# The last stage of a hybrid mixer and mixture-of-experts kernel moved into the experts' block, with work on three engines, and three smaller moves

## What was changed

- The last stage is no stage of its own any more. Its code stands behind the experts' code in the same block of each engine, so no barrier lies between. Its tiles lie in buffers of the experts' weights. A semaphore that GpSimd raises after the last scatter has landed releases the loads; the gain is loaded before that.
- Of tiles 0 to 5, GpSimd multiplies the sum by the gain, and ScalarE scales the product by the root. Tiles 6 and 7 are scaled by VectorE as before.
- The first two gathers are issued in the routing stage, ahead of its barrier. The 5 matmuls of filling work in front of the experts become 2 and 32 small ones.
- In the first stage a root of a constant stands first on ScalarE, and the root of tile 0 comes right after its square.
- v is projected into banks 4 and 5 instead of 6 and 7, and waits only for the copies of q.

```diff
+                act.wait_ge(s_one, 1)
+                act.activation(one[:, 1:2], one[:, 0:1], ACT.Sqrt)
                 for half in range(2):
                     for i in range(4 * half, 4 * half + 4):
                         square(i)
-                        if i % 4:
+                        if i == 0:
+                            root(0)
+                        if i % 4 and i > 1:
                             root(i - 1)
...
-                waits(0)(pe, "raw", 4)
+                waits(0)(pe, "raw", 2)
                 waits(0)(pe, "w2", 16)
                 for n in range(KT):
-                    self.gdn_project(pe, S, wqkv, 2, 6, n)
+                    self.gdn_project(pe, S, wqkv, 2, 4, n)
...
-                        act.activation(raw[:, m, 3 + half * HALF:3 + (half + 1) * HALF], self.bank[(4, 6, 6)[m] + half][:],
+                        act.activation(raw[:, m, 3 + half * HALF:3 + (half + 1) * HALF], self.bank[(4, 6, 4)[m] + half][:],
...
-                W(pe, "raw", 6)
+                W(pe, "raw", 4)
...
-            W1(pe, "raw", 4)
+            W1(pe, "raw", 2)
...
-                pool.memset(self.xg_early[:], 0.0)
+                pool.memset(self.xg_early[:], 0.0).then_inc(S["wz"], 1)
+                pool.wait_ge(S["wz"], 3)
+                pool.wait_ge(S["lists"], 1)
+                for j in range(2):
+                    pool.tensor_copy(self.ifrom[:, j:j + 1], self.slot_from[:, j:j + 1]).then_inc(S["ix"], 1)
+                    pool.wait_ge(ST[j], 16 * (NT // 2))
+                pool.wait_ge(S["ix"], 2)
+                self.pass_gate(pool)
+                for j in range(2):
+                    self.gather(pool, self.xg_early[:, j, :], j, self.gathered[j])
...
-                for _ in range(5):
+                for _ in range(2):
                     pe.matmul(bank[7][:], self.con("ident"), self.cons[:, 0:HALF], start=True, stop=True)
+                lo, hi = slice(0, CR), slice(CR, P)
+                for pairs in (((lo, lo), (hi, hi), (lo, hi), (hi, lo)), ((lo, lo), (hi, hi), (lo, lo), (hi, hi))):
+                    for q in range(4):
+                        for r, o in pairs:
+                            pe.matmul(bank[7 if r == lo else 6][o, q * CR:(q + 1) * CR], self.con("ident")[r, 0:CR], self.cons[r, 0:CR], start=True, stop=True)
...
+        def final_sp(sp):
+            sp.dma_start(gain[:], self.i["norm_final"].partition_broadcast(P)).then_inc(S["g"], 16)
+            sp.wait_ge(S["all"], 1)
+            for i in range(NT):
+                sp.dma_start(y[i], yv[:, i, :, :]).then_inc(Y[i], 16)
...
+        def final_act(act):
+            act.activation(root[:], self.con("ones")[:, 0:1], ACT.Sqrt)
+            for i in range(NT):
+                act.wait_ge(S["b"], i + 1)
+                if i:
+                    act.wait_ge(S["ss"], i)
+                act.activation(sq[:], x2[:, i, :], ACT.Square, accum_out=ss[:, i:i + 1]).then_inc(S["ss"], 1)
+                if 0 < i <= on_pool:
+                    act.wait_ge(S["gained"], i)
+                    act.wait_ge(S["rt"], i)
+                    act.activation(y[i - 1][:, 1, :], y[i - 1][:, 0, :], ACT.Copy, scale=ss[:, i - 1:i]).then_inc(S["o_act"], 1)
+                act.wait_ge(S["rc"], i + 1)
+                act.activation(ss[:, i:i + 1], ss[:, i:i + 1], ACT.Sqrt).then_inc(S["rt"], 1)
+
+        def final_pool(pool):
+            pool.sem_inc(S["all"], 1)
+            pool.wait_ge(S["g"], 16)
+            for i in range(on_pool):
+                pool.wait_ge(S["b"], i + 1)
+                pool.tensor_tensor(y[i][:, 0, :], x2[:, i, :], gain[:], ALU.mult).then_inc(S["gained"], 1)
...
+            dve.wait_ge(S["g"], 16)
+            for i in range(NT):
+                summed(i)
+                if i:
+                    mean(i - 1)
+                if i > on_pool:
+                    scaled(i - 1)
+            mean(NT - 1)
+            scaled(NT - 1)
...
-            self.run_stage(self.final_stage)
```

More of the change, by code:

```diff
@@ L182, in norm_stage @@
             rs = self.sb(c, "x_rs", [P, NT])
+            one = self.sb(c, "x_one", [P, 2])
+            s_one = self.sem(c, "x_one_set")
             s_par, s_ident, s_con, s_ss, s_ms, s_rc, s_rs, s_xn, s_tr, s_par_t, s_par_ok = (
@@ L234, in scaled @@
                     dve.tensor_scalar(x[:, i, :], x[:, i, :], rs[:, i:i + 1], None, ALU.mult).then_inc(s_xn, 1)
+                dve.memset(one[:, 0:1], 1.0).then_inc(s_one, 1)
                 for half in range(2):
@@ L782, in gdn_pe @@
         for n in range(KT, KT + 4):
-            self.gdn_project(pe, S, t["wqkv"], 2, 6, n)
+            self.gdn_project(pe, S, t["wqkv"], 2, 4, n)
         W(pe, "qn", 1)
@@ L1666, in route_stage @@
                 "wz", "small", "wr", "prod", "x2", "ss", "ms", "rc", "rt", "h2", "turn", "turned", "log", "lg",
-                "step", "oh", "rank", "sel", "rr", "slot", "cnt")}
+                "step", "oh", "rank", "sel", "rr", "slot", "cnt", "lists", "ix")}
             ST = [self.sem(c, f"rt_stored{j}") for j in range(2)]
@@ L1913, in _ @@
                 self.slot_lists(dve, step, bank[7][:, 0:E], vs, self.slot_to[:, 0:E], self.slot_from[:, 0:E])
+                dve.sem_inc(S["lists"], 1)
     def slot_lists(self, dve, step, sums, vs, to, frm):
@@ L1920, in slot_lists, with gather @@
         step(dve.tensor_scalar(frm, to, 1, None, ALU.logical_shift_right))
+    def gather(self, pool, dst, j, sem):
+        pool.indirect_dma_start(dst, None, self.h2d, bass.IndirectOffsetOnAxis(ap=self.ifrom[:, j:j + 1], axis=0),
+                                bounds_check=T - 1, oob_is_err=False).then_inc(sem, 16)
     def load_expert(self, eng, e, w, sem):
@@ L1941, in expert_stage @@
             yo = self.wp[:].rearrange("p m k c -> p (m k c)")[:, 0:2 * D].rearrange("p (a b) -> p a b", a=2)
-            ifrom, ito = f("from", [NR], U32), f("to", [2], U32)
+            ifrom, ito = self.ifrom, f("to", [2], U32)
             names = ("turn", "ta", "tv", "gu", "si", "hid", "ht", "htc", "dn", "ya", "yv", "ix", "init")
@@ L1953, in expert_stage @@
             WL = self.w_landed
-            GA = [self.sem(c, f"ex_gathered{j}") for j in range(NR)]
+            GA = self.gathered
             SC = [self.sem(c, f"ex_scattered{j}") for j in range(2)]
             V = {n: self.sem(c, "ov_" + n) for n in names + ("w", "ga", "sc")}
+            final_sp, final_act, final_dve, final_pool = self.final_parts(c)
             block = c.enter_context(nc.Block())
@@ L1962, in gather @@
             def gather(pool, b, sem):
-                pool.indirect_dma_start(xg[b], None, self.h2d, bass.IndirectOffsetOnAxis(ap=ifrom[:, b:b + 1], axis=0),
-                                        bounds_check=T - 1, oob_is_err=False).then_inc(sem, 16)
+                self.gather(pool, xg[b], b, sem)
             def scatter(pool, b, sem):
@@ L2009, in _ @@
                 further(sp, body)
+                final_sp(sp)
             @block.gpsimd
@@ L2017, in fetch @@
                     gather(pool, j, GA[j])
[L2019 to L2024, removed]
+                pool.memset(xg_late[:], 0.0).then_inc(S["init"], 1)
+                pool.wait_ge(S["init"], 1)
+                for j in range(2, NR):
+                    fetch(j, j, j - 1)
                 def body(it):
@@ L2029, in body @@
                         e, b = it * NR + j, j % 2
-                        n = NR + 2 * e + 1
+                        n = NR + 2 * e - 1
                         if last:
-                            n = NR + 2 * NR * it + j
+                            n = NR + 2 * NR * it + j - 2
                         else:
@@ L2071, in _ @@
                 further(pool, over, lambda: pool.wait_ge(O["lists"], 1), scattered)
+                final_pool(pool)
             def pe_turn(pe, b, sem):
@@ L2186, in _ @@
                 further(act, over)
+                final_act(act)
             def dve_turned(dve, b, n, SS):
@@ L2273, in _ @@
                 further(dve, over, over_lists)
[L2276 to L2328, removed]
@@ new lines, in _, with final_parts, final_dve, summed @@
+                final_dve(dve)
+    def final_parts(self, c):
+        late = self.mixT[:].rearrange("p (a k) d -> p a k d", k=2)
+        early = self.gu_early[:].rearrange("p j a n -> p (j a n)").rearrange("p (a k d) -> p a k d", k=2, d=D)
+        y = [late[:, i, :, :] for i in range(4)] + [early[:, i, :, :] for i in range(4)]
+        gain = self.sb(c, "fin_gain", [P, D])
+        sq = self.sb(c, "fin_sq", [P, D])
+        ss = self.sb(c, "fin_ss", [P, NT])
+        root = self.sb(c, "fin_root", [P, 1])
+        x2 = self.x2
+        S = {n: self.sem(c, "fin_" + n) for n in ("all", "g", "a", "b", "ss", "ms", "rc", "rt", "o", "gained", "o_act", "out")}
+        Y = [self.sem(c, f"fin_y{i}") for i in range(NT)]
+        yv = self.yd.rearrange("(i p k) d -> p i k d", p=P, k=2)
+        on_pool = NT - 2
+        def final_sp(sp):
[4 more added lines that the diff above has]
```

(30 more changed lines are left out.)

## The computation

```python
def rms_norm(x, gain):
    xf = x.astype(jnp.float32)
    y = xf * lax.rsqrt(jnp.mean(xf * xf, axis=-1, keepdims=True) + NORM_EPS)
    return (y * gain.astype(jnp.float32)).astype(x.dtype)
...
        h = rms_norm(x, norm_mix[l])
        x = x + hybrid_mixer(h, w_in[l], w_out[l], ...)
        h = rms_norm(x, norm_ffn[l])
        x = x + hierarchical_moe(h, ...)      # 32 experts, top 2, gate * expert(h)
    return rms_norm(x, norm_final)
```

## The kernel as it stood

| what | value |
|---|---|
| time, median of 3 | 1346.96 us (1344.13 to 1347.5) |
| profiled execution, its own time | 1343.8 us |
| its span | 1341.9 us |
| TensorE busy | 1235.0 us, 92% |
| VectorE / ScalarE / GpSimd busy | 550.0 / 377.2 / 109.7 us |
| experts' stage | about 909 to 1299 us |
| last stage | 1298.9 to 1341.9 us |
| issue to landing of a scatter into `expert_rows` | 3.1 us least (the last one), 7.4 us median |
| DMA in 1290 to 1292 us | busy share 0.29 and 0.39 |
| DMA in 1292 to 1299 us | idle |
| DMA in 1318 to 1326 us | 393 to 430 GB/s |
| lists of the experts ready, by VectorE | 908.5 us |

### Profiler output for the unedited kernel

How to read it: one execution, slowest core, us unless ns; L and a number is a source line. 1 busy time by engine, 2 the same in 40 slices (tenths; PEclk the granted TensorE clock), 3 DMA queues, 4 the chain that set the end, 5 groups by cost and what they waited for, 6 DMA issues and landing times. The chain is left out here.

```text
span 1341.9 us, 22648 instructions
## 1 busy us (share of the span) xinstructions
PE 1235.0 (92%) x9275; PEld 728.3 (54%) x9275; DVE 550.0 (41%) x1092; ACT 377.2 (28%) x687; POOL 109.7 (8%) x164
## 2 busy tenths in 40 slices
PE   6999999898999999999999999998999999999930
PEld 4444756565777476575855755554554554444510
DVE  3227654444310385656856535442111111111118
ACT  4274424242222351624416221111111111111113
POOL 0000000000000010100101000002222222222100
PEclk9999999999999999999999999998999999999975
DMA  5200100003000201101105033007999988899427
GB/s 222 69 0 3 33 18 2 2 2 111 3 1 1 79 19 31 32 18 32 34 2 199 22 126 146 32 17 238 336 325 329 325 314 315 309 322 316 185 108 301
DMA packets 114163, 167.05 MB, mean 124 GB/s; under 512 B 11286, under 2 KB 96796, under 8 KB 108956
## 3 DMA queue, kind: packets, MB, share of 16 engines
q1 hardware_dynamic: 104860, 148.98, 31.9%
q0 software_dynamic: 9216, 16.80, 3.4%
HBM read 157.34 MB, written 25.18 MB: 136 GB/s over the span
## 5 line engine op out<-in xcount | busy, mean ns | idle before, releaser
L750 PE MATMUL bank<-hT_or_x,w_three 128*128 128x512 f32 x384 | 177.9, 599 | 4.1 <-ACT gdn_raw L653 2.1
L2083 PE MATMUL bank<-w_gate_up_early,lru_w_or_z 128*128 128x512 f32 x256 | 112.6, 593 | 0.7 <-ACT lru_w_or_z L2153 0.7
L2083 PE MATMUL bank<-mixT,lru_w_or_z 128*128 128x512 f32 x256 | 112.5, 592 | 0.0
L750 PEld LDWEIGHTS bank<-hT_or_x,w_three 128*128 128x128 f32 x384 | 68.9, 192 | 70.0 <-issue 66.3
L2153 ACT ACTIVATE lru_w_or_z<-bank 128x512 f32<-128x512 f32 x32 | 19.1, 597 | 270.5 <-PE bank L2075 270.5
L2228 DVE COPY ex_hid_t<-bank 128x256 f32<-128x256 f32 x32 | 13.6, 425 | 187.1 <-PE bank L2088 187.1
L1097 PE MATMUL bank<-hT_or_x,w_three 128*128 128x512 f32 x192 | 89.9, 607 | 0.0
L2083 PEld LDWEIGHTS bank<-mixT,lru_w_or_z 128*128 128x128 f32 x256 | 48.7, 190 | 61.1 <-issue 61.1
L2083 PEld LDWEIGHTS bank<-w_gate_up_early,lru_w_or_z 128*128 128x128 f32 x256 | 48.5, 190 | 61.2 <-issue 61.2
L603 POOL TENSOR_TENSOR gdn_work<-gdn_work,cons_sb 128x512 f32<-128x512 f32 x8 | 12.8, 1620 | 642.1 <-ACT gdn_work L675 642.1
L1092 PE MATMUL bank<-arena 64*64 64x64 f32 x1280 | 57.6, 221 | 5.6 <-ACT arena L1401 4.9
(11 more groups left out here) (397 smaller groups left out, 1913.2 us busy)
## 6 DMA issues: line engine op xcount, KB each, us to landing
w_gate_up_early<-moe_w_gate SPq DMA_DIRECT2D x16, 1024.0 KB, 5.7
w_gate_up_early<-moe_w_up SPq DMA_DIRECT2D x16, 1024.0 KB, 10.2
w_down_early<-moe_w_down SPq DMA_DIRECT2D x16, 1024.0 KB, 12.1
mixT<-moe_w_gate SPq DMA_DIRECT2D x16, 1024.0 KB, 5.7
mixT<-moe_w_up SPq DMA_DIRECT2D x16, 1024.0 KB, 10.3
ex_w_down<-moe_w_down SPq DMA_DIRECT2D x16, 1024.0 KB, 12.1
w_three<-w_in SPq DMA_DIRECT2D x18, 512.0 KB, 3.8
fin_y<-expert_rows SPq DMA_DIRECT2D x8, 1024.0 KB, 13.2
```

The lines of the kernel that those rows point to most:

```text
L750: ins = pe.matmul(self.bank[b0 + half][:], wqkv[:, m, kt, :], self.hT[:, kt, half * HALF:(half + 1) * HALF], start=kt == 0, stop=kt == KT - 1)
L2083: ins = pe.matmul(bank[gb][:], xt[:, b, kt, :], W[w][0][:, kt, :], start=kt == 0, stop=kt == KT - 1)
```

## Expected

The prediction took TensorE to bound the middle of the program, but not the places where the change acts. Savings of 4 + 7 + 2 + 1 + 1 = 15 us off 1347 gave 1332 us, range 1327 to 1338.

## On the chip

| | before | changed |
|---|---|---|
| time, median of 22 runs each | 1345.28 us | 1348.74 us |
| range | 1340.98 to 1348.73 | 1345.47 to 1352.33 |
| span of the profiled execution | 1341.9 us | 1349.0 us |

What follows compares the result with a forecast made beforehand.

Steps and rivals of the forecast that it cites:

- stage end between last scatter and last stage: Between last scatter and first load of the last stage: dropping barrier and semaphore clearing saves 4 us of about 6.7.
- last stage with GpSimd and ScalarE: Last stage: six of eight third passes leave VectorE, saving 7 us, as reading and writing 12.6 MB nearly binds at 30.
- start, early root: First stage: TensorE waits 5.3 us for the first scaled tile; early root and table load save 2 us.
- v in the banks of q: Projection of v: at most the 2.1 us TensorE waits for copies of k goes; 1 us taken as saved.
- early gathers: Before the experts: the first gather, at 911.08 us, moves up by 1 us, booked as 1 us saved.
- 2.56 + 0.35 = 2.9 us a tile: Last stage: VectorE's need per tile once six third passes leave it, 23.6 us in all.
- the forecast of 35.5: Last stage: its end about 35.5 us after the first load's issue instead of 43.
- without a gap: Last stage before the change: VectorE works gaplessly from 1303.69 to 1338.3 us, 4.1 us a tile.
- the strongest way to the other side: Last stage: GpSimd and VectorE slow each other in SBUF, products take twice 3.24 us, total about 1351; chance of slower 0.03.
- The mean of 1.62 us: Last stage: GpSimd's time for a 128x512 product, taken as 3.24 us for a tile and 19.4 for six.
- the 3.1 us that the forecast took: End of the experts' stage: time from the last scatter's issue until its data had landed.

## Review

### Why the prediction was wrong

The prediction was 1332 us, 15 us faster; measured are 1348.74 us, 3.5 us slower. The main cause: two parts of the change that were booked as gains of 7 and 1 us are losses of 3.3 and 7.1 us. The larger loss comes from the two gathers issued ahead of a barrier, the smaller from GpSimd's products, which hold up VectorE in the last stage. With both undone the kernel took 1340.96 us (ratio to before 0.9959), with only the gathers and their filling work put back 1342.61 us (0.9982), with only the scaling given back to VectorE 1346.55 us (1.0008). The slowdown of 0.23% lies within the 0.3% to which the prediction gave a chance of 0.04; to a gain of more it gave 0.93.

| term | forecast | measured in the profiles |
|---|---|---|
| stage end between last scatter and last stage | -4 | -4.6 |
| last stage with GpSimd and ScalarE | -7 | +3.3 |
| start, early root | -2 | -1.8 |
| v in the banks of q | -1 | 0 |
| early gathers | -1 | +7.1 |
| sum | -15 | +4.0 |

**Last stage, the first step that failed.** With six of eight scalings given to GpSimd and ScalarE, "it then needs 2.56 + 0.35 = 2.9 us a tile" was said of VectorE. This took for granted that VectorE keeps its pace while GpSimd multiplies. It doesn't: a pass that meets a product of 2.35 us takes 3.33 us instead of 1.28, and a tile costs 4.83 us instead of 4.1 before. With the product left out, VectorE does a tile in 2.76 us and the stage takes 34.4 us, near the forecast of 35.5. So the arithmetic of VectorE's passes was about right and the independence of the engines was wrong. (Before the change VectorE didn't work quite without a gap, as the forecast has it: it was idle for 1.3 us in the first tile.) That the two engines slow each other in SBUF stood in the prediction as the strongest way to the other side, with a chance of 0.03, and had no term in the sum. A sign of it stood in the trace of the kernel before, in the delta-rule stage:

```profile
472.78 1.23 DVE L903 SCALAR_TENSOR_TENSOR gdn_work<-gdn_work 128x1024 f32<-128x1024 f32 x1 [5.19 <-ACT gdn_work L671]
...
473.36 1.78 POOL L603 TENSOR_TENSOR gdn_work<-gdn_work,cons_sb 128x512 f32<-128x512 f32 x1 [422.40 <-ACT gdn_work L675]
...
476.51 1.27 POOL L605 TENSOR_TENSOR gdn_work<-gdn_work,cons_sb 128x512 f32<-128x512 f32 x1
```

A product of 128x512 that starts inside a pass of VectorE with two SBUF tiles took 1.78 us there, and one of the same size a little later 1.27. Nothing there was as long as the new pairs, so it was a sign and no measure. The mean of 1.62 us that the forecast doubled to 3.24 for a full tile held that waiting already; a full tile takes GpSimd 2.35 us. The size of the way to the other side was therefore too large (52 us for the stage; 46.3 measured). Its total of 1351 us didn't follow from its terms either: 9 us more in the last stage and 8 us of other savings make 1348 us out of 1347. That this is close to the measured time is luck, as it counts the early gathers as a gain of 1 us. The Trainium skill, on its page "SBUF — State Buffer", section "Who interferes with whom", says that a VectorE instruction with two SBUF inputs contends with a GpSimd instruction that reads SBUF, and calls the ports that the two share an exclusive lock. The trace agrees: both of VectorE's passes read two SBUF tiles, and 1.08 us of the 3.33 lie after the product's end.

**Early gathers, the other step that failed.** "The first gather moves up by 1 us" was right (from 2.6 to 1.5 us after the lists), and it said nothing of what the gather would do to the barrier behind it. GpSimd's drain at the end of the block takes 6.39 us when gathers are in flight, and all engines stand there: TensorE idles 10.4 us where it had idled 2.0, and only then begins filling work that used to run while the gathers were in flight. With gathers and filling work put back the first turning came 8.0 us after the lists, with the gathers early 14.6 and with them early but no filling work 9.2, where the kernel before has 7.5. So of the 7.1 us some 1.7 are the late barrier and 5.4 the filling work behind it. What the drain waits for is shown in part: with GpSimd made to wait for the landing first, the drain took 0.32 us and TensorE started no sooner. The Trainium skill's page "Perfetto Trace Analysis", section "DMA Instruction — SWDGE (GPSIMD)", says that the profile's row of such a transfer ends when the descriptors are written and not when the data has moved. The rows agree: 1.22 and 0.99 us for the two instructions, 4.4 and 5.0 us to landing.

**Stage end.** Forecast 4 us, measured 4.6 (9.76 to 5.18). A drain of 5.29 us and the barrier are gone. The last scatter takes 4.9 us to land instead of 3.3 (the 3.1 us that the forecast took is the shortest of all scatters, not the last one), probably because the gain's load of 512 KB now runs beside it; no run shows the kernel without that load. That takes part of the saving back.

**Start.** Forecast 2 us for the early root in the first stage, measured 1.8: the first projection matmul starts at 15.37 us instead of 17.16, and the lead stands at 1.7 us when the delta-rule stage begins. The same code started its projection at 14.73 us in the profile with both parts undone, so this term is only good to some 0.6 us.

**V in the banks of q.** Forecast 1 us for projecting v into the PSUM banks of q. The 2.1 us of waiting for the copies of k are gone, but TensorE now waits 2.6 us for ScalarE's squares in the same four heads. The forecast said that some would come back; all of it came back. The lead is 1.7 us at the first head of that stage and 1.8 at its last.

**What the profile adds by chance.** The profiled spans differ by 7.1 us and the medians by 3.5. Up to the early gathers the changed kernel, the one in which VectorE scales all tiles and the one without product hold the same instructions, yet their lists are ready at 909.6, 905.5 and 905.7 us. Part of this, 1.0 to 1.2 us, is there before 810 us. The windows of 811 to 818 us show the rest, first of the changed kernel, then of the one without product (busy time of each engine, then the granted clock):

```profile
811.00:818.00 7.00, 7.00 (x41) 4.35 (x39) 4.19 (x22) 1.08 (x5) 0.00 (x0) 0.59 0.28 114
```

```profile
811.00:818.00 7.00, 7.00 (x19) 3.24 (x19) 4.88 (x20) 0.92 (x3) 0.00 (x0) 1.00 0.16 64
```

In the changed kernel the granted clock fell to 0.5 (1.2 GHz) for 6.8 us after TensorE had idled 2.46 us near 810. Of eight profiled runs of this program four show this and four, that of before among them, don't, with the same idle time. From the first matmul behind that idle time to the lists the four take 99.0 to 99.3 us and the other four 96.1 us each. So 2.9 us of the profiled span come from the clock and are no part of the change. Without them the profiles differ by 4.2 us, which is about the sum of 4.0 in the table and a little more than the 3.5 of the medians.

### What to carry to other kernels

Before work moves from VectorE to GpSimd, look at the operands: if both read SBUF and VectorE's instruction reads two tiles, the two ran one after the other here, and a helper whose part takes longer (2.35 us) than what it takes off (a pass of 1.28 us) makes the whole slower. A scaling by one factor for each row ran on ScalarE without slowing VectorE (2.76 us a tile). And an asynchronous transfer issued ahead of a barrier isn't free because its issue takes 1 us: look at what the barrier waits for, and place work that hides the transfer on the side where the transfer now flies.

### What was not expected of the hardware

- GpSimd's drain at the end of a block takes 6.1 to 6.4 us right behind two gathers and 0.32 us when it has waited for their landing, but 5.29 us at the end of the experts' stage, where the scatter had landed already.
- A product of 128x1024 fp32 on GpSimd takes 2.35 us when no pass of VectorE runs as it starts, and 3.24 to 3.32 us when it starts inside one.
- The same instructions, behind the same idle time of TensorE, took 96.1 us in four executions and 99.0 to 99.3 us in four others, in which the granted clock had fallen to 0.5 for some 7 us.
